# Sample rows' state products and the preamble moved between short-convolution pieces

## The chip, the cores and the metric

The kernel runs on the 8 cores of one Trainium2 chip, one program on all of them. Core b has prompt sequence b (2048 tokens) and 16 of the 128 sample rows, and no data pass between cores. The metric is the device time in microseconds of the slowest core; the median of three runs is shown, and one further execution was profiled.

## What is computed

Two layers and a final RMSNorm, on a prompt (zero initial state) and on one new token for each sample row (given state):

```python
q, k, v, g, a_low, hb, gate_b, gate_c, z_b = split(rmsnorm(x) @ w_in)      # layer 0
log_a = logsigmoid(a_low @ w_gate_up + b_gate_up) / 16
S_t = diag(a_t) S_{t-1} + k_t^T v_t;  o_t = q_t S_t                        # 4 heads, state 128 x 256 each
o = rmsnorm(o) * silu(g)
y = gate_b * dwconv3(gate_c * hb) * silu(z_b)                              # short convolution
x = x + concat(o, y) @ w_out
a, a_gate, z = split(rmsnorm(x) @ w_in_c + b_in)                           # layer 1
u = a * sigmoid(a_gate)
x = x + (silu(layernorm(dwconv31(u) + b)) * silu(z)) @ w_out_c + b_out
```

Every state is an output too: for each core 16 sample rows x 4 heads x 128 x 256 in f32, 8 MB read and 8 MB written.

## The kernel before

There are three stages. Each engine's instructions stand in one hand-written order, function by function (pe_..., act_..., dve_..., pool_..., sp_...), and the engines wait for each other by semaphores. POOL and SP also issue the DMAs, each in its order, so a wait on POOL holds up every DMA behind it. DMAs that cast f32 weights to bf16 are issued by POOL.

**Stage 1, short convolution** (P1SEQ, L40, and p1_steps, L251). The rows of x are normalised (n, m) and transposed on TensorE (x) into hT. A piece p c.b is channel block c (8 of 128 channels) by token block b (5 of 416, the last with the 16 sample rows): four groups of 8 matmuls (L721), for hb, gate_c, z and gate_b, into four PSUM banks of a ring of eight (r8). ACT copies hb out, applies silu to z and a tap; DVE does the other products and writes yT. P1SEQ lists the order up to p2.4; behind it come the 25 pieces p3.0 to p7.4. The weights of block c are one DMA of POOL into Wsc slot c mod 5 (pool_wsc, L568); for c of 5 and more POOL first waits until the pieces of block c-5 have read the slot.

**Stage 2, attention** (pe_P2, L921, and act_P2, dve_P2, pool_A, sp_A). A preamble for the sample rows (16) and for tile 0: gate codes (pe_low, pe_la), their cumulated decays (pe_b), q, k, v (pe_proj_s, pe_proj), transposes (pe_tqk), scores (pe_sc). Then 16 steps, one for each tile of 128 tokens, software-pipelined: step t has the outputs of tile t and the projections of tile t+1, and ends with the output projection of tile t, from yT with Wob (pe_out_y, L843) and from the attention output with Wot (pe_out_o, L853). SP loads the rows of x for the residual and stores the sum x1. PSUM banks 0 to 4 are a ring (r5); 5 and 6 hold the outputs, 7 the sample rows' (ob).

**Sample states.** State j is head j mod 4 of the sample pair j div 4, 256 KB, 32 in all. Steps 0 to 7 have four each, in two pairs. The path of one: POOL loads it into one of four slots s0r[j mod 4] (pool_s0, L578); ACT casts it to bf16 (act_cast, L1255); TensorE makes k^T v into a PSUM bank (L903) and adds q S to ob (L914), where it waits for the casts of both states of the pair (pe_state, L894); DVE updates the state in its slot (dve_state, L1644); POOL stores the slot (L610) and, when that has landed, loads state j+4 there. The loop, in pool_A:

```python
for j in range(32):
    pool.wait_ge(*is_read(("pd", j)))
    pool.dma_start(out=D["glas"][...], in_=s0b[j % 4]).then_inc(S("s0_dma%d" % (j % 4)), 16)
    if j < 28:
        pool_s0(j + 4)        # waits for S("s0_dma%d" % (j % 4)) >= 32 * (j // 4 + 1), then loads
    if j % 4 == 3 and j > 3:
        pool_h1(j // 4 - 1)
```

The rest of the sample rows' work is spread over steps 9 to 14. From step 8 on POOL adds the second layer's output bias to xt (pool_xb, L645) before x1 is stored; for the rows of steps 0 to 7 it adds the bias in stage 3 (pool_row, L652). pool_h1 (L639) scales the transposed input of layer 1.

**Stage 3, the Conformer layer** (pe_C and the others), is touched only where the bias was added.

Of the kernel before, what the change touches and what calls it, by code (L numbers as in the profile page):

```python
# [56 lines left out]
def build_nc():  # L57
# [100 lines left out]
    usT = sghr[:NS].rearrange("s a n -> s (a n)")  # L158
    aS = om[:, 0:256].bitcast(F32)
    qS = omTf[:, 0:128]  # L160
    s0r = sb("s0r", [128, 4, 512], F32, esG)
    s0b = [s0r[:, i, :].rearrange("p (h v) -> p h v", h=2) for i in range(4)]
    osb = s0r[:, 0, 0:256]
    sgs = s0r[:, 2, 0:256]
    bobp = [s0r[:, 1, :], s0r[:, 3, :]]
    snr = sb("snr", [128, 2, 512], BF16, esG)
    oms = snr[:, 0, 0:256]
    kms = [sb("kms%d" % i, [128, 2, 128], BF16, esG) for i in range(2)]
    vS = sb("vS", [128, 256], BF16, esG)
    kS = sb("kS", [128, 128], BF16, esG)  # L170
    aT = sb("aT", [128, 128], F32, esG)
    qT = sb("qT", [128, 128], BF16, esG)
    qaM = sb("qaM", [128, 16 * 129], BF16, esG)
    omTs = sb("omTs", [128, 2, 128], BF16, esG)
    modm = sb("modm", [128, 128], F32, esG)
# [244 lines left out]
    def sp_x1(t):  # L420
# [1627 lines left out]
```

## Time and profile before

| | us |
|---|---|
| median of 3 runs | 962.2 (961.48 to 962.33) |
| the profiled execution's own time | 963.81 |
| span of its slowest core, core 2 | 962.6 |
| spans of the other cores | 952.3 to 961.6 |
| TensorE busy in the span of core 2 | 876.9 (91%) |
| DVE, ACT, POOL busy | 513.8, 457.9, 266.5 |

All times in the profile count from the start of core 2's span. Busy time of TensorE is that of matmuls; its clock is the share that was granted, 1.0 being 2.4 GHz. A row in order of time says when a group of instructions began, how long it took, the engine and the line of the kernel, the tiles it wrote and read, how often (xN), and in square brackets how long the engine stood idle before it and what ended that. A DMA's row gives the time that its issue took on the engine; its landing is told apart.

### The profile page before, as it was taken

To read this page: it belongs to the slowest core of one execution; us is meant where nothing else is said; L and a number is where in the kernel's file an instruction comes from. 1 tells how busy PE (TensorE), PEld (TensorE's weight loads), DVE (VectorE), ACT (ScalarE), POOL (GpSimd) and SP (SyncE) were. 2 spreads that over 40 slices of the span, in tenths; PEclk is the share of its full clock that TensorE was granted. 3 is DMA by queue.
4 is the path that set the end of the run, shared out by engine and by line. 5 is a ranking of instruction groups with operands and counts; after the bars stand their busy time and mean duration, and the time that the engine had idled before them with its cause. 6 is when DMAs were issued, how large, how long until landed. Compare 5 with 4: busy or idle time off the path is not lost.

```text
span 962.6 us, 17318 instructions; the slowest of 8 cores (952.3 to 962.6 us)
## 1 busy us (share of the span) xinstructions
PE 876.9 (91%) x5393; PEld 464.6 (48%) x5447; DVE 513.8 (53%) x949; ACT 457.9 (48%) x941; POOL 266.5 (28%) x253
## 2 busy tenths in 40 slices
PE   2899999999878999999999999978999889999995
PEld 1555555555433444444444544434555555554542
DVE  3677656555535455555443433433355554357886
ACT  4554222222244666666566655533333334665664
POOL 3000100000021233333212211226465557634540
PEclk9999999999979899999999999989999999999998
DMA  9992299600036555545433232495597556645385
GB/s 233 231 177 45 33 166 171 113 1 1 1 94 147 142 175 162 157 154 154 121 88 74 70 99 72 105 169 152 173 181 191 131 154 178 183 129 150 80 315 221
DMA packets 98469, 129.82 MB, mean 135 GB/s; under 512 B 39615, under 2 KB 73935, under 8 KB 97325
## 3 DMA queue, kind: packets, MB, share of 16 engines
q1 hardware_dynamic: 84093, 83.89, 30.1%
q0 software_dynamic: 14288, 44.83, 23.7%
q8 instruction: 46, 0.75, 0.3%
q14 instruction: 42, 0.34, 0.1%
HBM read 109.42 MB, written 40.57 MB: 156 GB/s over the span
## 4 chain that ended last, share of the span: by engine, by line
PE 65%; ACT 13%; DMA 8%; DVE 6%; issue 6%; SPq 1%; ACTq 0%; POOL 0%; DVEq 0%; POOLq 0%
PE ps L721 19%; PE ps L780 10%; PE ps L1009 9%; PE ps L1056 6%; PE ps L859 5%; PE ps L851 5%; PE ps L1080 4%; PE ps L1024 3%; DMA sb_hT<-sb_xn 2%; DMA glas<-sb_s0r 2%; DMA sb_rr<-x 2%; ACT sb_rr L1158 1%; DMA sb_cc<-ud 1%; ACT sb_om L1226 1%; ACT sb_Sbf L1218 1%
## 5 line engine op out<-in xcount | busy, mean ns | idle before, releaser
L721 PE MATMUL ps<-sb_hT,sb_Wsc 128*128 128x416 bf16 (+1 forms) x1280 | 226.6, 340 | 1.2 <-DVE sb_hT L1480 1.2
L780 PE MATMUL ps<-sb_rr,sb_hT 128*128 128x512 bf16 x745 | 175.9, 386 | 5.8 <-ACT sb_sghr L1249 4.3
L721 PEld LDWEIGHTS ps<-sb_hT,sb_Wsc 128*128 128x128 bf16 x1280 | 125.7, 98 | 100.7 <-issue 4.6
L1009 PE MATMUL ps<-sb_hT,sb_rr 128*128 128x416 bf16 (+1 forms) x640 | 118.1, 347 | 9.2 <-DVE sb_cc L1745 9.2
L780 PEld LDWEIGHTS ps<-sb_rr,sb_hT 128*128 128x128 bf16 x768 | 74.6, 99 | 92.9 <-issue 15.9
L665 POOL TENSOR_TENSOR sb_cc<-sb_cc 128x640 bf16<-128x640 f32 x64 | 80.0, 1278 | 62.9 <-PE ps L1024 62.6
L581 POOL DMA_DIRECT2D sb_s0r<-sgla x32 | 23.1, 722 | 258.9 <-DVE sb_yT L1519 140.8
L1009 PEld LDWEIGHTS ps<-sb_hT,sb_rr 128*128 128x128 bf16 x640 | 63.3, 100 | 62.3 <-issue 15.9
L1745 DVE SCALAR_TENSOR_TENSOR sb_cc<-ps,sb_smalls,sb_cc 128x416 bf16<-128x416 f32 (+1 forms) x40 | 37.7, 946 | 56.2 <-ACT sb_cc L1392 56.2
L1392 ACT ACTIVATE sb_cc<-ps,sb_smalls 128x416 f32<-128x416 f32 (+1 forms) x40 | 24.1, 604 | 88.9 <-PE ps L1009 88.8
L1190 ACT ACT_TABLE_LOAD x15 | 19.2, 1283 | 88.6 <-PE ps L752 81.9
L851 PE MATMUL ps<-sb_Wob,sb_yT 128*128 128x512 bf16 x249 | 60.9, 387 | 0.4
L859 PE MATMUL ps<-sb_rr,sb_omTf 128*128 128x512 bf16 x247 | 59.4, 380 | 0.5
L1172 ACT ACTIVATE sb_szb<-ps 128x416 f32<-128x416 f32 (+1 forms) x40 | 20.6, 515 | 74.6 <-PE ps L721 74.6
L1056 PE MATMUL ps<-sb_hT,sb_rr 128*128 128x512 bf16 x249 | 55.5, 379 | 0.6 <-issue 0.3
L1614 DVE TENSOR_TENSOR sb_xt<-ps,sb_xt 128x512 f32<-128x512 f32 x32 | 22.1, 692 | 58.8 <-PE ps L859 58.8
L1505 DVE SCALAR_TENSOR_TENSOR sb_tb<-sb_ub,sb_smalls,sb_tb 128x416 f32<-128x416 f32 (+1 forms) x40 | 25.8, 645 | 48.9 <-ACT sb_tb L1174 48.9
L1170 ACT COPY sb_rr<-ps 128x416 f32<-128x416 f32 (+1 forms) x40 | 20.0, 500 | 60.5 <-PE ps L721 60.3
L1080 PE MATMUL ps<-sb_rr,sb_cc 128*128 128x512 bf16 x187 | 43.0, 390 | 3.4 <-POOL sb_cc L694 2.7
L643 POOL TENSOR_TENSOR sb_hT<-sb_hT,sb_smalls 128x1024 bf16<-128x1024 bf16 x16 | 30.4, 1901 | 55.8 <-DMA sb_hT<-sb_xn 55.7
L694 POOL TENSOR_TENSOR sb_cc<-sb_cc 128x512 bf16<-128x512 f32 x24 | 33.1, 1380 | 44.6 <-ACT sb_cc L1359 43.5
L1584 DVE SCALAR_TENSOR_TENSOR sb_Ut<-sb_Ut,sb_dec,ps 128x256 f32<-128x256 f32 x60 | 26.1, 477 | 32.6 <-PE ps L826 32.4
(256 smaller groups left out, 1342.7 us busy)
## 6 DMA issues: line engine op xcount, KB each, us to landing
sb_rr<-x SPq DMA_DIRECT2D x16, 512.0 KB, 16.9
sb_xt<-x SPq DMA_DIRECT2D x16, 512.0 KB, 4.8
sb_s0r<-sgla POOLq DMA_DIRECT2D x32, 256.0 KB, 3.5
glas<-sb_s0r POOLq DMA_DIRECT2D x32, 256.0 KB, 3.9
x1d<-sb_xt SPq DMA_DIRECT2D x16, 512.0 KB, 3.3
yd<-sb_cc SPq DMA_DIRECT2D x64, 128.0 KB, 5.3
sb_cc<-yd SPq DMA_DIRECT2D x32, 256.0 KB, 4.3
sb_Wsc<-w_sc POOLq DMA_DIRECT2D x7, 1024.0 KB, 31.6
```

The costliest lines, as they stand in the source:

```text
L643: pool.tensor_tensor(out=cols, in0=cols, in1=sm["g1T"].rearrange("p (k o) -> p k o", o=1).broadcast_to([128, 8, 128]), op=ALU.mult).then_i ...
L665: pool.tensor_tensor(out=Wcv[g % 8].rearrange("k m (p c) -> k (m p) c", p=8), in0=eye16.rearrange("k (o c) -> k o c", o=1).broadcast_to([1 ...
L694: pool.tensor_tensor(out=ycT[b][:, c, :], in0=sl[k % 2], in1=szc[u % 10][:, 512 * (b % 2):512 * (b % 2 + 1)], op=ALU.mult).then_inc(S("poo ...
L721: mm = pe.matmul(bk(key)[:, :n], Wsc[c % 5][:, g, kc, :], hT[:, kc, 416 * b:416 * b + n], start=(kc == 0), stop=(kc == 7))
L780: mm = pe.matmul(bk((nm, t))[:nt(t), :], hT[:, kc, col0(t):col0(t) + nt(t)], WG[nm][:, kc, :], start=(kc == 0), stop=(kc == 7))
L851: pe.matmul(bk(key)[:], yT[:, c, col0(t):col0(t) + 128], Wob[:, c, n * 512:(n + 1) * 512], start=(c == 0), stop=False)
L859: mm = pe.matmul(bk(key)[:], omTf[:, kc * 128:(kc + 1) * 128], Wot[:, kc, n * 512:(n + 1) * 512], start=False, stop=(kc == 7))
L1009: mm = pe.matmul(bk(key)[:, :n], Wab[c][:, kc, g, :], hT[:, kc, 416 * b:416 * b + n], start=(kc == 0), stop=(kc == 7))
L1024: mm = pe.matmul(bk(key)[:, 256 * i:256 * (i + 1)], Wcv[g % 8][:, m, :], X[c % 2][:, g % 8, 4 - m:260 - m], start=(m == 0), stop=(m == 4))
L1056: mm = pe.matmul(bk(key)[:], Wz[:, c, kc, :], hT[:, kc, 1024 * h + 512 * j:1024 * h + 512 * (j + 1)], start=(kc == 0), stop=(kc == 7))
L1080: mm = pe.matmul(bk(key)[:], ycT[b][:, c, 128 * p:128 * (p + 1)], Woc[:, c, n * 512:(n + 1) * 512], start=(c == 0), stop=(c == 7))
L1745: dve.scalar_tensor_tensor(out=uc[c % 2][:, :, 52 * b:52 * b + np_ // 8], in0=pa[:, :np_].rearrange("k (n p) -> k p n", p=8), scalar=bias, ...
```

## The change

The 25 pieces behind p2.4 get steps of other work between them: s0 to s3, the sample rows' preamble; t0 to t15, one pair of states each (TensorE's products, ACT's casts for the next pair, DVE's update); u0 to u3, the preamble of tile 0. PSUM bank 7 is then taken by ob, so the ring of these pieces has seven banks, and that of the attention steps six. Channel block 7's weights go to slot 0, as s0r and other tiles of the sample rows now lie where slots 2 to 4 and the convolution's temporaries were used until then. Wob and Wot are loaded in 16 chunks of 128 x 1024, one behind every second state. The sample rows' other work moves from steps 9 to 14 to steps 1 to 6, the us/up transposes into step 0, and POOL adds the bias in all steps (pool_row is gone). The matmuls, casts and updates themselves are the same ones. The diff, cut:

```diff
+p3.0 p3.1 p3.2 s0 p3.3 s1 p3.4 s2 p4.0 s3 p4.1 t0 p4.2 t1 p4.3 t2 p4.4 t3 p5.0 t4 p5.1 t5 p5.2 t6 p5.3 t7 p5.4 t8
+p6.0 t9 p6.1 t10 p6.2 t11 p6.3 t12 p6.4 t13 p7.0 t14 p7.1 t15 u0 p7.2 u1 p7.3 u2 p7.4 u3"""
+WSLOT = [0, 1, 2, 3, 4, 0, 1, 0]
+WIN = [0, 16, 16, 16, 16, 16, 32, 32]
...
+    s0r = sb("s0r", [128, 4, 512], F32, esS)
+    s0b = [s0r[:, i, :].rearrange("p (h v) -> p h v", h=2) for i in range(4)]
...
+    def r7(*keys):
+        for key in keys:
+            U.take(key, n7[0] % 7)
+            n7[0] += 1
+
+    UKEYS = [[("a", 0)], [("la", 0)], [("b", 0), ("bl", 0), ("q", 0), ("k", 0)],
+             [("tqk", 0), ("v0", 0), ("v1", 0), ("a", 1), ("sc", 0)]]
+    SKEYS = [[("a", 16)], [("la", 16), ("q", 16), ("k", 16)], [("pt2", 16)], [("v", 16), ("pt", 16)]]
...
+        U.take(key, (0, 1, 2, 3, 4, 7)[n5[0] % 6])
...
-        if t >= 8:
-            sp.wait_ge(S("pool_xb"), 2 * (t - 7))
+        sp.wait_ge(S("pool_xb"), 2 * (t + 1))
...
+                pool.wait_ge(*is_full(("P" + nm, c - 5 if c < 7 else 5, 4)))
         if c == 0:
             for g in (0, 2, 3, 1):
                 pool.dma_start(out=Wsc[0][:, g], in_=D["w_sc"][0, g]).then_inc(S("w0_in%d" % g), 16)
         else:
-            pool.dma_start(out=Wsc[c % 5][:], in_=D["w_sc"][c].rearrange("g p k n -> p g k n")).then_inc(S("wsc_in%d" % (c % 5)), 16)
+            pool.dma_start(out=Wsc[WSLOT[c]][:], in_=D["w_sc"][c].rearrange("g p k n -> p g k n")).then_inc(S("wsc_in%d" % WSLOT[c]), 16)
...
         pool_wsc(6)
+        for nm in ("hb", "gc", "zb", "gb"):
+            pool.wait_ge(*is_full(("P" + nm, 2, 4)))
+        for j in range(4):
+            pool_s0(j)
         pool.wait_ge(S("dve_xn"), 17)
         pool.dma_start(out=wg, in_=D["w_g"]).then_inc(S("w_in_g"), 16)
-        pool_wsc(7)
-        pool.dma_start(out=Wob[:], in_=D["w_ob"]).then_inc(S("w_in_ob"), 16)
-        pool.dma_start(out=Wot, in_=D["w_ot"]).then_inc(S("w_in_ot"), 16)
-        pool.wait_ge(S("dve_y"), 40)
-        for j in range(4):
-            pool_s0(j)
-        for j in range(4):
-            pool.dma_start(out=xos[32 * j:32 * j + NS, :], in_=D["xs"][:, 256 * j:256 * (j + 1)]).then_inc(S("xs_row"), 16)
         for j in range(32):
             pool.wait_ge(*is_read(("pd", j)))
             pool.dma_start(out=D["glas"][2 * (j // 4):2 * (j // 4) + 2, j % 4].rearrange("s d v -> d s v"), in_=s0b[j % 4]).then_inc(S("s0_dma%d" % (j % 4)), 16)
             if j < 28:
                 pool_s0(j + 4)
-            if j % 4 == 3 and j > 3:
-                pool_h1(j // 4 - 1)
-        pool_h1(7)
-        pool.wait_ge(S("s0_dma1"), 32 * 8)
-        pool.wait_ge(S("s0_dma3"), 32 * 8)
+            if j % 2 and j < 17:
+                pool.dma_start(out=Wob[:, j // 2], in_=D["w_ob"][:, j // 2]).then_inc(S("w_in_ob"), 16)
+            if j % 2 and j >= 17:
+                pool.dma_start(out=Wot[:, j // 2 - 8], in_=D["w_ot"][:, j // 2 - 8]).then_inc(S("w_in_ot"), 16)
+            if j == 17:
+                pool_wsc(7)
+        for j in range(4):
+            pool.dma_start(out=xos[32 * j:32 * j + NS, :], in_=D["xs"][:, 256 * j:256 * (j + 1)]).then_inc(S("xs_row"), 16)
+        for i in range(4):
+            pool.wait_ge(S("s0_dma%d" % i), 32 * 8)
         for n in range(2):
-            pool.dma_start(out=bobp[n], in_=D["bobc"][:, 512 * n:512 * (n + 1)]).then_inc(S("s0_dma%d" % (2 * n + 1)), 16)
-        pool.wait_ge(S("s0_dma1"), 32 * 8 + 16)
-        pool.wait_ge(S("s0_dma3"), 32 * 8 + 16)
-        for t in range(8, 13):
+            pool.dma_start(out=bobp[n][:], in_=D["bobc"][:, 512 * n:512 * (n + 1)]).then_inc(S("bobp_in"), 16)
+        pool.wait_ge(S("bobp_in"), 32)
+        for t in range(13):
...
-    def pool_row(q):
-
-        pool.wait_ge(*xo_in(q))
-        pool.tensor_tensor(out=xo[q], in0=xo[q], in1=bobc, op=ALU.add).then_inc(S("pool_row"), 1)
...
+                pe_samples(c)
+            elif kind == "t":
+                pe_state(2 * c)
+            elif kind == "u":
+                pe_first(c)
...
+    def pe_samples(i):
+
+        if i == 0:
+            pe_low(16)
+        elif i == 1:
+            pe_la(16)
+            pe_proj_s("q")
+            pe_proj_s("k")
+        elif i == 2:
+            pe.wait_ge(*is_read(("q", 16)))
+            pe.wait_ge(*is_free(("pt2", 16)))
+            pe.transpose(bkb(("pt2", 16))[:, 0:128], qS[:], identb[:]).then_inc(*fills(("pt2", 16)))
+        elif i == 3:
+            pe_proj_s("v")
+            pe.wait_ge(*is_read(("la", 16)))
+            pe.wait_ge(*is_free(("pt", 16)))
+            pe.transpose(bk(("pt", 16))[:, 0:128], aS[:], identf[:]).then_inc(*fills(("pt", 16)))
+
+    def pe_first(i):
+
+        if i == 0:
+            pe_low(0)
+        elif i == 1:
+            pe_la(0)
+        elif i == 2:
+            pe_b(0)
+            pe_proj(0, "q")
+            pe_proj(0, "k")
+        elif i == 3:
+            pe_tqk(0)
+            pe_proj(0, "v0")
+            pe_proj(0, "v1")
+            pe_low(1)
+            pe_sc(0)
...
+            elif kind == "t" and c < 15:
+                act_cast(2 * c + 2)
+                act_cast(2 * c + 3)
+            elif kind == "u":
+                act_first(c)
...
+        if j == 0:
+            for nm in ("hb", "gc", "zb", "gb"):
+                act.wait_ge(*is_full(("P" + nm, 3, 4)))
...
+    def act_us():
+
+        act.wait_ge(*is_read("ob"))
         for half in range(2):
             act.wait_ge(*is_full(("us", half)))
             act.copy(out=usT[:, half * 512:(half + 1) * 512], in_=bk(("us", half))[:16, :]).then_inc(*reads_out(("us", half)))
         act.wait_ge(*is_full(("up", 0)))
         act.copy(out=ustT[:], in_=bk(("up", 0))[:16, 0:128]).then_inc(*reads_out(("up", 0)))
+
+    def act_P2():
+        act.wait_ge(S("dve_y"), 40)
+        for i in range(4):
+            act.wait_ge(S("s0_dma%d" % i), 32 * 8)
         for t in range(16):
             nx = t < 15
             if nx:
                 act_front1(t + 1)
+            if t == 0:
...
+            elif kind == "t":
+                dve_state(2 * c)
+                dve_state(2 * c + 1)
+                if c % 2 and c < 12:
+                    dve_kms(c // 2 + 2)
+            elif kind == "u":
+                dve_first(c)
...
-            dve.wait_ge(S("pool_row"), q + 1)
+            dve.wait_ge(*xo_in(q))
```

## Rows read from the trace of the kernel before

**Rows 1.** Spans and mean granted clock of the cores: the slowest one.

```profile
core 2: 962.6 us, clock 0.973
```

**Rows 2.** TensorE in order of time: start us, us, line, tiles, count [idle before].

```profile
119.77 142.13 PE L721 MATMUL ps<-sb_hT,sb_Wsc 128*128 128x400 bf16 x814
...
272.78 6.29 PE L780 MATMUL ps<-sb_rr,sb_hT 128*128 128x512 bf16 x16
...
286.60 0.38 PE L752 MATMUL ps<-sb_wgu,sb_aaug 128*128 128x512 bf16 x1 [0.79 <-ACT sb_sghr L1305]
...
477.28 0.38 PE L752 MATMUL ps<-sb_wgu,sb_aaug 128*128 128x512 bf16 x1
...
605.61 0.38 PE L752 MATMUL ps<-sb_wgu,sb_aaug 128*128 128x512 bf16 x1
...
656.51 3.79 PE L1009 MATMUL ps<-sb_hT,sb_rr 128*128 128x416 bf16 x12 [4.04 <-DVE sb_cc L1745]
```

**Rows 3.** Windows: width, busy us of PE, PEld, DVE, ACT, POOL; clock, DMA share, GB/s.

```profile
150.00:175.00 25.00, 25.00 (x145) 13.96 (x143) 15.40 (x34) 6.70 (x13) 0.00 (x0) 1.00 1.02 171
262.00:287.20 25.20, 16.15 (x183) 8.80 (x187) 9.93 (x25) 8.62 (x20) 4.83 (x8) 0.73 0.30 86
520.00:541.00 21.00, 20.56 (x123) 10.27 (x123) 8.84 (x18) 12.34 (x30) 4.38 (x3) 1.00 0.27 76
541.00:563.50 22.50, 22.07 (x183) 11.61 (x184) 9.00 (x18) 12.42 (x30) 4.39 (x3) 1.00 0.26 71
```

**Rows 4.** POOL in order of time; a DMA's row is its issue.

```profile
122.86 0.75 POOL L576 DMA_DIRECT2D sb_Wsc<-w_sc  x1 [4.12 <-PE ps L721]
...
322.17 0.70 POOL L581 DMA_DIRECT2D sb_s0r<-sgla  x1 [2.81 <-DMA glas<-sb_s0r]
...
341.37 1.91 POOL L643 TENSOR_TENSOR sb_hT<-sb_hT,sb_smalls 128x1024 bf16<-128x1024 bf16 x1
343.21 0.75 POOL L610 DMA_DIRECT2D glas<-sb_s0r  x1
346.48 0.72 POOL L581 DMA_DIRECT2D sb_s0r<-sgla  x1 [2.51 <-DMA glas<-sb_s0r]
347.20 0.73 POOL L610 DMA_DIRECT2D glas<-sb_s0r  x1
352.39 0.72 POOL L581 DMA_DIRECT2D sb_s0r<-sgla  x1 [4.46 <-DMA glas<-sb_s0r]
...
490.30 1.15 POOL L619 DMA_DIRECT2D sb_s0r<-bobc  x2 [0.46 <-issue]
...
855.24 1.28 POOL L694 TENSOR_TENSOR sb_cc<-sb_cc 128x512 bf16<-128x512 f32 x1 [21.52 <-ACT sb_cc L1359]
```

**Rows 5.** Who waited for whom: us in total, times, longest us.

```profile
POOL sb_s0r L581 <- DMA glas<-sb_s0r: 118.1, 28, 13.7
```

**Rows 6.** TensorE in order of time, around one pair of states.

```profile
346.52 0.39 PE L903 MATMUL ps<-sb_vS,sb_kms 32*128 32x256 bf16 x4
...
347.17 3.63 PE L780 MATMUL ps<-sb_rr,sb_hT 128*128 128x512 bf16 x15
```

**Rows 7.** DMA issues (KB each, median us to landing) and landings of state stores, loads.

```profile
sb_Wob<-w_ob POOLq DMA_DIRECT2D x1, 2048.0 KB, 50.4
sb_rr<-w_ot POOLq DMA_DIRECT2D x1, 2048.0 KB, 62.0
...
DMA to landing us min/median/max: 2.6/3.9/13.9
...
DMA to landing us min/median/max: 3.0/3.5/7.4
```

**Rows 8.** The lines of ACT's casts and DVE's state updates: ns min/median/max, first and last start.

```profile
L1260 ACT CAST sb_snr<-sb_s0r x32: 617/630/651, 284.8 to 461.0; 128x512 bf16<-128x512 f32 x32
...
L1650 DVE SCALAR_TENSOR_TENSOR sb_s0r<-sb_s0r,sb_aT,ps x64: 473/476/483, 287.8 to 464.6; 128x256 f32<-128x256 f32 x64
```

**Rows 9.** A window behind an idle stretch of TensorE; columns as in rows 3.

```profile
656.50:660.30 3.80, 3.79 (x13) 1.77 (x14) 0.73 (x1) 0.00 (x0) 1.07 (x1) 0.58 0.62 180
```

More of the change, by code:

```diff
@@ L144, in build_nc @@
     esB.close()
+    esS = ExitStack()
+    sb("pad0", [128, 4096], F32, esS)
+    s0r = sb("s0r", [128, 4, 512], F32, esS)
+    s0b = [s0r[:, i, :].rearrange("p (h v) -> p h v", h=2) for i in range(4)]
+    qaM = sb("qaM", [128, 16 * 129], BF16, esS)
+    snr = sb("snr", [128, 2, 512], BF16, esS)
+    kms = [sb("kms%d" % i, [128, 2, 128], BF16, esS) for i in range(2)]
+    qkp = sb("qkp", [128, 128], F32, esS)
+    sb("pad1", [128, 120 + 2048 + 2768], F32, esS)
+    vS = sb("vS", [128, 256], BF16, esS)
+    kS = sb("kS", [128, 128], BF16, esS)
+    aT = sb("aT", [128, 128], F32, esS)
+    qT = sb("qT", [128, 128], BF16, esS)
+    qS = sb("qS", [128, 128], BF16, esS)
+    aS = sb("aS", [128, 128], F32, esS)
+    esS.close()
+    qk = rr[:, 17240:17241]
+    augS = rr[:, 17248:17264].bitcast(BF16)
     esG = ExitStack()
+    Ut = sb("Ut", [128, 4, 256], F32, esG)
+    Sbf = sb("Sbf", [128, 4, 256], BF16, esG)
+    om = sb("om", [128, 1024], BF16, esG)
     qkT = sb("qkT", [128, 8, 128], BF16, esG)
@@ L157, in build_nc @@
     sgh = [sghr[:, i, :] for i in range(2)]
[L158 to L175, printed above, removed]
+    vbf.append(sb("vbf1", [128, 1024], BF16, esG))
+    xn1 = sb("xn1", [128, 1024], BF16, esG)
+    eb = sb("eb", [128, 512], F32, esG)
+    enb = sb("enb", [128, 512], F32, esG)
     aaug = sb("aaug", [128, 128], BF16, esG)
-    dec = [sb("dec%d" % i, [128, 4], F32, esG) for i in range(3)]
+    dec3 = sb("dec", [128, 3, 4], F32, esG)
+    dec = [dec3[:, i, :] for i in range(3)]
     ossq = sb("ossq", [128, 4], F32, esG)
@@ L255, in p1_steps @@
             yield s[0], v[0], v[-1]
-        for c in range(3, 8):
-            for b in range(5):
-                yield "p", c, b
+    n7 = [0]
+    def r7(*keys):
[5 more added lines that the diff above has]
+    SKEYS = [[("a", 16)], [("la", 16), ("q", 16), ("k", 16)], [("pt2", 16)], [("v", 16), ("pt", 16)]]
     P1NO, HOUT = {}, {}
@@ L676, in pool_C @@
                 pool.dma_start(out=Woc[:, g // 4 - 6], in_=D["w_oc"][:, g // 4 - 6]).then_inc(S("woc_in"), 16)
-            if 39 <= g < 63 and g % 8 == 7:
-                pool_row(g // 8 - 4)
-        for q in range(3, 8):
-            pool_row(q)
         pool.wait_ge(S("out_ccs"), 48)
@@ L1184, in act_P1, with act_samples, act_first @@
                 act_piece(c, b)
+            elif kind == "s":
+                act_samples(c)
+            elif kind == "t" and c < 15:
[3 more added lines that the diff above has]
+                act_first(c)
+    def act_samples(i):
+        if i == 1:
+            act_front1(16)
+            act.activation(out=bk(("la", 16))[:, 0:128], in_=bk(("la", 16))[:, 0:128], func=AF.Ln, bias=one_t[:, 0:1]).then_inc(S("act_l1s"), 1)
+            act.wait_ge(S("act_l1s"), 1)
+            act.activation(out=aS[:], in_=bk(("la", 16))[:, 0:128], func=AF.Exp, scale=-1.0 / 16).then_inc(*reads_out(("la", 16)))
+        elif i == 2:
+            act.wait_ge(*is_full(("pt2", 16)))
+            act.copy(out=qT[:], in_=bkb(("pt2", 16))[:, 0:128]).then_inc(*reads_out(("pt2", 16)))
+            act_cast(0)
+            act_cast(1)
+        elif i == 3:
+            act.wait_ge(*is_full(("v", 16)))
+            act.copy(out=vS[:], in_=bk(("v", 16))[:, 0:256]).then_inc(*reads_out(("v", 16)))
+            act.wait_ge(*is_full(("pt", 16)))
+            act.copy(out=aT[:], in_=bk(("pt", 16))[:, 0:128]).then_inc(*reads_out(("pt", 16)))
+    def act_first(i):
+        if i == 1:
+            act_front1(0)
+        elif i == 2:
+            act_front2(0)
+        elif i == 3:
+            act_v(0, 0)
+            act_v(0, 1)
     def act_front1(t):
@@ L1262, in act_x1 @@
     def act_x1(t):
-        no = t if t < 12 else t + 1
+        no = t if t < 4 else t + 1
         for half in range(2):
@@ L1654, in dve_P2, with dve_first @@
+    def dve_first(i):
+        if i == 0:
+            dve.tensor_scalar(out=trib16[:], in0=trib[:], scalar1=-1.0 / 16, scalar2=None, op0=ALU.mult).then_inc(S("dve_trib"), 1)
+            dve_low(0)
+        elif i == 2:
+            dve_qe(0)
+            dve_ke(0)
+        elif i == 3:
+            dve_tqk(0)
+            dve_low(1)
+            dve_sc(0)
     def dve_P2():
         dve.wait_ge(S("dve_y"), 40)
-        dve.wait_ge(S("consts_in"), 48)
-        dve.tensor_scalar(out=trib16[:], in0=trib[:], scalar1=-1.0 / 16, scalar2=None, op0=ALU.mult)
@@ L1682, in dve_P2 @@
-        dve_low(1)
-        dve_sc(0)
+        for i in range(4):
+            dve.wait_ge(S("s0_dma%d" % i), 32 * 8)
+        dve.wait_ge(S("dve_qk"), 1)
+        dve.wait_ge(*is_full("ob"))
+        dve.scalar_tensor_tensor(out=osb[:], in0=vS[:], scalar=qk, in1=bk("ob")[:, 0:256], op0=ALU.mult, op1=ALU.add).then_inc(*reads_out("ob"))
+        dve.tensor_copy(out=modm[:].rearrange("p (o c) -> p o c", o=4), in_=eye32[:].rearrange("p (o c) -> p o c", o=1).broadcast_to([128, 4, 32])).then_inc(S("dve_modm"), 1)
```

251 lines of the change are left out of this document (100 added, 151 removed).

## The prediction

> **What bounds the kernel now.** I read the spans of the cores first: core 2 ends last, at 962.6 us [rows 1], and its profile is the one used here. Then TensorE's instructions in order of time, to see where it stands still. In the short-convolution stage it doesn't: its matmuls, L721, run on without a gap for 142 us, to 261.9 [rows 2], and in the table of windows it is busy 25.00 of 25.00 us at the full granted clock [rows 3]. The pieces of channel block 2 end at 122.86, where POOL's wait for them ends [rows 4], so the 25 pieces behind take 139.0 us, 5.56 each. After them TensorE loses time twice. The preamble, from 261.9 to the first gate product at 286.60 [rows 2], is 24.7 us with 16.15 of busy time at a mean clock of 0.73 [rows 3]. And the eight steps with states take 190.7 us (286.60 to 477.28), the six behind them 128.3 (to 605.61) [rows 2]: 23.8 us against 21.4.
>
> Next I asked what paces the steps with states, and read POOL's instructions in order of time. POOL runs one loop there: store state j, wait until it has landed, load state j+4 into the same slot, store j+1. Its rows stand one behind the other [rows 4]: 0.73 us for the store's issue, a wait, 0.72 for the load's issue. By the list of waits these are 118.1 us in 28 times, 4.2 each [rows 5]. So a state costs the loop some 5.65 us, and a step of four some 23: in these steps POOL's loop is as long as TensorE's work. That is what the change disturbs.
>
> **The change, part by part.** The sum is made against the profiled execution, 963.8 us (span 962.6 and 1.2 around it); it lies 1.6 over the median of the three runs, 962.2, and the 1.6 are taken off at the end.
>
> Preamble. Removed: 24.7 us. Of its 16.15 busy us, 16 large matmuls took 6.29 at the low clock [rows 2] where 15 take 3.63 at the full one [rows 6]; so it would be some 13.3 us at full clock. The us/up transposes, 1.1 (an estimate from their share of it), stay, in step 0; 12.2 us move between pieces, where the clock is full. No row shows the entry into step 0 after the change, where the first mask and gate follow the last products: 1 us, between 0 and 5.
>
> State products. Both matmul groups of a pair take 0.65 us (346.52 to 347.17 [rows 6]); 16 pairs make 10.4, behind pieces, where nothing on TensorE hides them. Preamble and products together: -24.7 + 12.2 + 1.1 + 1 + 10.4 = 0.
>
> Attention steps. Of the six steps without states 3.0 us belong to other sample products (half of it the output product, 22.07 against 20.56 busy [rows 3]), which only move to earlier steps; a bare step is (128.3 - 3.0) / 6 = 20.9. Eight steps at 20.9 instead of 190.7: -23.5 us. The bias additions that POOL gains in steps 0 to 7 fall on an engine that loses the loop there; the store of x1 and, behind it in SP's queue, the next row's load now wait for them in all steps, as they did in steps 8 to 15, whose length I use.
>
> The loop. It moves with the states, from steps of 23 us with four states each to pieces with two each, and its order on POOL stays: the load of j+4 still waits for the landing of j, in the same four slots. TensorE needs 5.56 + 0.65 = 6.2 us from one pair to the next. POOL needs, for a pair, the issues of two stores and two loads (2.9), that of one chunk of output weights, which every odd j now adds (0.6, half of 1.15 [rows 4]), and two waits. No row shows these waits with that chunk on the queue and without SP's traffic. Below: a store with no load just ahead of it, behind L643's 1.91 us, waits 2.5 [rows 4]. Above: both at the mean, 4.2 [rows 5], and the whole of a chunk once, 1.5 (Wot lands 12.1 us behind Wob [rows 7], 2048 KB, so 256 KB take 1.5). I take 2.9 for the store behind a load alone, nearest to the 2.81 of a quiet stretch [rows 4], since SP issues nothing in this stage; and 3.9 for the one behind the chunk, some of whose 1.5 passes during issues. A pair: 2.9 + 0.6 + 2.9 + 3.9 = 10.3 us; its ends are 8.5 and 13.4.
>
> So the loop sets the pace, not TensorE. Pair 0 stands behind piece p4.1, pair 15 behind p7.1; the loads for pair 15 go out after 14 turns: 14 x 10.3 = 144.2. Around them lie the update of pair 0 on DVE, behind that piece's own work (4, an estimate; one update is 0.48 [rows 8]), channel block 7's weights, which stand in the same queue once (1 MB at the chunk's rate: 6), the last load's landing (3.3; the median is 3.5 [rows 7]) and two casts (1.2 [rows 8]): 158.7 us from pair 0 to pair 15. TensorE's own work there is 15 x 6.2 = 93.3, so **it stands still for 65.4 us.** It can't run past, as the product with the cast state is ahead of the next piece in its order; queued behind it are pieces p4.2 to p7.1. ACT waits for the load ahead of the next piece's copies; behind these wait DVE's taps and, with them, the next state's update.
>
> Covered, at no cost: the first four loads go out at some 124 us behind at most 4 MB of weights, 24 us at 171 GB/s [rows 3], and pair 0 comes after 160. Channel block 7's weights go out nine pairs in, five turns before their use. The last output chunk goes out behind pair 15, some 26 us of pieces and tile-0 work ahead of step 0; without that cover it would cost up to 8. The POOL additions taken out of the second layer (L655) give nothing: POOL then stands idle for 21.52 us until ACT delivers [rows 4].
>
> The Trainium skill, DMA: Bandwidth & Descriptors, section Anatomy of one DMA, puts a transfer at 2.0 us and its bytes over 436 GB/s; by that estimate a store of 256 KB takes 2.6 us, a pair 8.7, and the sum would be some 22 us lower. The trace's fastest store agrees, with 2.6; its median is 3.9 [rows 7].
>
> **Sum**: 963.8 + 0 - 23.5 + 65.4 - 1.6 = 1004 us. With 8.5 us per pair, and 3 less for block 7's weights, it is 976; with 13.4 it is 1048.
>
> **Rivals.** *The loop is hidden after all* (faster). With SP silent a store would land so soon that a pair takes no longer than TensorE's 6.2 us; then the sum is 963.8 - 23.5 - 1.6 = 939. It decides from a pair of 7.3 us downward, where the stall, 14 x 7.3 + 14.5 - 93.3, is as long as the steps' gain; that takes waits of 1.9 us each. For it: in this stage the DMA engines have nothing else to do but the chunks. Against it: none of the 32 stores landed sooner than 2.6 us [rows 7].
>
> *The clock stays down* (slower still). After 4.04 us without work TensorE's granted clock was 0.58 in the 3.8 us that followed, the lower level (1.2 GHz) for most of them [rows 2, 9]. In my forecast it stands still some 4 us in each turn, and the slow part of the next piece passes inside the next stall. Were the clock down for whole pieces, a turn would be 2 x 6.2 = 12.4 us of TensorE work, longer than the loop's, and the stall's place would be taken by 15 x 6.2 = 93 us more: 1032. Against it: in that row the clock was low for less than the length of one piece. The Trainium skill, TensorE: Matmul & The Clock Gate, section HAM oscillation, tells of bursts between waits that each begin slowly; the row agrees.
>
> *It comes out even*: a pair happens to take about 7.3 us.
>
> **How the numbers follow.** About 0.2%, 2 us, is what a measurement of this kernel can tell from no change. Loop-bound at 8.5 to 13.4 us per pair: 0.81, at 1004 us. Clock down: 0.09. Hidden: 0.08. Even: 0.02. So faster 0.08, same 0.02, slower 0.90. The range leaves out the hidden case and the upper end of the likeliest one, where both waits have all of SP's traffic and the chunk: 974 to 1036, with the clock rival inside.
>
> **What would show it.** Right: in the changed profile POOL's loads wait for the store's landing 28 times, one behind the other, from about 168 to 320 us; TensorE waits some 4 us for ACT's cast of a state in each turn from pair 2 on; the first attention step begins some 65 us later than 286.6; and steps take 21 us from the first on. Wrong: POOL waiting for the state's update instead, so that the loop has room; TensorE without stalls from p4.2 to p7.1; or steps that still take 23 us.

## The result, and the profile after

The changed kernel took 1007.42 and 1004.15 us, the kernel before 962.2, 961.48 and 962.33: slower, by a ratio of 1.0449 (95% interval 1.041 to 1.0489). 1004 was forecast. In some executions, two of the changed kernel's four among them, one die of the chip ran at a lower clock and was slower than the other, whatever the kernel; these are left out, or the other die's cores alone are used, which is then said. The profiled execution is the one of 1007.42 us; its slowest core, read here against [rows 1]:

```profile
core 1: 1006.1 us, clock 0.956
```

GpSimd's queue in order of time (in the rows GpSimd is POOL, VectorE DVE, ScalarE ACT, SyncE SP, TensorE PE) shows the loop in its new place: store of a state (L629), wait, load into the same place (L604), store, wait, load, one piece of output weights (L633, later L635).

```profile
179.09 0.72 POOL L604 DMA_DIRECT2D sb_s0r<-sgla  x1 [2.84 <-DMA glas<-sb_s0r]
179.80 0.57 POOL L633 DMA_DIRECT2D sb_Wob<-w_ob  x1
180.34 0.73 POOL L629 DMA_DIRECT2D glas<-sb_s0r  x1
186.16 0.72 POOL L604 DMA_DIRECT2D sb_s0r<-sgla  x1 [5.09 <-DMA glas<-sb_s0r]
186.88 0.71 POOL L629 DMA_DIRECT2D glas<-sb_s0r  x1
190.50 0.72 POOL L604 DMA_DIRECT2D sb_s0r<-sgla  x1 [2.91 <-DMA glas<-sb_s0r]
191.29 0.55 POOL L633 DMA_DIRECT2D sb_Wob<-w_ob  x1
191.83 0.71 POOL L629 DMA_DIRECT2D glas<-sb_s0r  x1
...
267.64 0.75 POOL L599 DMA_DIRECT2D sb_Wsc<-w_sc  x1
268.37 0.72 POOL L629 DMA_DIRECT2D glas<-sb_s0r  x1
282.01 0.72 POOL L604 DMA_DIRECT2D sb_s0r<-sgla  x1 [12.91 <-DMA glas<-sb_s0r]
```

Read two starts of the same kind: first stores of a pair stand at 180.34 and 191.83, 11.5 us apart (from 171.71 to 256.62, eight turns, 10.6 each). Nowhere in these rows does GpSimd wait for a state's update: each pause is a store on its way. Behind channel block 7's weights (L599) one wait is 12.91 us. The list of waits sums it up, and shows who passes it on; it answers to [rows 5].

```profile
POOL sb_s0r L604 <- DMA glas<-sb_s0r: 109.3, 27, 12.9
```
```profile
ACT sb_snr L1333 <- DMA sb_s0r<-sgla: 123.6, 28, 12.0
```
```profile
PE ps L969 <- ACT sb_snr L1333: 52.6, 14, 11.1
```

TensorE in order of time, with the products of a pair (L958 for k^T v, L969 with the cast state) and the piece behind them (L735), answers to [rows 2, 6]:

```profile
173.84 0.40 PE L969 MATMUL ps<-sb_snr,sb_qaM 128*32 128x256 bf16 x4
174.17 5.80 PE L735 MATMUL ps<-sb_hT,sb_Wsc 128*128 128x416 bf16 x32
179.90 0.39 PE L958 MATMUL ps<-sb_vS,sb_kms 32*128 32x256 bf16 x4
184.59 0.61 PE L969 MATMUL ps<-sb_snr,sb_qaM 128*32 128x256 bf16 x4 [4.30 <-ACT sb_snr L1333]
185.13 8.01 PE L735 MATMUL ps<-sb_hT,sb_Wsc 128*128 128x400 bf16 x32
...
336.96 0.39 PE L958 MATMUL ps<-sb_vS,sb_kms 32*128 32x256 bf16 x4
...
367.49 0.38 PE L807 MATMUL ps<-sb_wgu,sb_aaug 128*128 128x512 bf16 x1
```

The first two pairs follow each other in 6.4 us, as the first four places are full. From pair 2 on TensorE stands still and each piece behind a stall is slow: 8.01 us for 32 matmuls, where 32 took 5.80 ahead of the stall. The last pair is at 336.96, the first attention step (L807) at 367.49 in place of 286.60.

All cores show the same. The table has means over cores, from the starts of these instructions in each core's trace, in us; "steps 0 to 13" runs from the start of step 0 to that of step 14, the third stage from the first convolution product to the end, with 40.6 us (within 0.4) between the two in every kernel. E3 and E4 are means of die 0 alone, for which before has 313.3 in the third stage and a span of 957.9; E6's die 0 alone has 122.0 and, in the third stage, 306.0.

| | pair 0 to 15 | first step at | steps 0 to 13 | third stage | span |
|---|---|---|---|---|---|
| before | 174.6 | 286.6 | 318.2 | 311.8 | 957.3 |
| after | 163.7 | 360.8 | 292.8 | 302.4 | 996.8 |
| E5, clock kept up | 164.4 | 359.2 | 292.9 | 303.6 | 996.0 |
| E4, pieces ahead | 153.8 | 348.3 | 292.8 | 303.2 | 984.8 |
| E2, row additions back | 162.8 | 359.1 | 292.7 | 310.4 | 1002.9 |
| E3, before, rows late | 175.0 | 287.9 | 318.4 | 306.1 | 953.4 |
| E6, loads on SyncE | 121.2 | 315.2 | 293.0 | 308.5 | 957.1 |
| E8, other order | 121.8 | 316.9 | 292.7 | 304.2 | 954.6 |
| E7, eight places | 96.1 | 288.4 | 292.8 | 303.4 | 925.3 |

So the mean core's 39.5 us are +74.2 ahead of the first step, -25.4 in the steps, and -9.4 in the third stage. The last had been costed at nothing.

### The profile page after: what moved, and what is told of

Read it like the earlier page. It is cut to its first block, busy times and chain, and to the rows that moved or that the text cites. A ratio compares the mean times of both kernels' runs of the same rounds, so it can differ in the third digit from the quotient of the medians.

```text
span 1006.1 us, 17425 instructions; the slowest of 8 cores (989.4 to 1006.1 us)
## 1 busy us (share of the span) xinstructions
PE 894.0 (89%) x5447; PEld 468.1 (47%) x5447; DVE 503.2 (50%) x949; ACT 466.1 (46%) x947; POOL 275.9 (27%) x275
## 4 chain that ended last, share of the span: by engine, by line
PE 62%; DMA 15%; DVE 7%; issue 6%; ACT 6%; POOL 2%; DVEq 0%; SPq 0%; ACTq 0%; POOLq 0%
PE ps L835 16%; DMA glas<-sb_s0r 11%; PE ps L1044 11%; PE ps L735 10%; PE ps L914 5%; PE ps L906 5%; PE ps L1091 5%; PE ps L1059 3%; PE ps L1115 2%; DMA sb_hT<-sb_xn 2%; DMA sb_rr<-x 2%; POOL sb_s0r L604 1%; ACT sb_rr L1193 1%; DVE sb_cc L1868 1%; DVE sb_rr L1894 1%
## 5 line engine op out<-in xcount | busy, mean ns | idle before, releaser
L735 PE MATMUL ps<-sb_hT,sb_Wsc 128*128 128x416 bf16 (+1 forms) x1280 | 252.8, 362 | 2.7 <-DVE sb_hT L1538 2.7
L735 PEld LDWEIGHTS ps<-sb_hT,sb_Wsc 128*128 128x128 bf16 x1280 | 131.1, 104 | 120.3 <-issue 36.7
L835 PE MATMUL ps<-sb_rr,sb_hT 128*128 128x512 bf16 x768 | 171.5, 379 | 1.1 <-ACT sb_rstd L1355 1.1
L1044 PE MATMUL ps<-sb_hT,sb_rr 128*128 128x416 bf16 (+1 forms) x640 | 114.7, 341 | 4.2 <-DVE sb_cc L1817 4.2
L673 POOL TENSOR_TENSOR sb_xt<-sb_xt,sb_bobp 128x512 f32<-128x512 f32 x30 | 37.4, 1267 | 238.5 <-DVE sb_xn L1690 238.5
L1333 ACT CAST sb_snr<-sb_s0r 128x512 bf16<-128x512 f32 x32 | 19.6, 620 | 124.0 <-DMA sb_s0r<-sgla 123.6
L1551 DVE TENSOR_TENSOR sb_ub<-ps,sb_rr 128x416 f32<-128x416 f32 (+1 forms) x40 | 23.5, 588 | 94.0 <-ACT sb_rr L1205 85.8
L604 POOL DMA_DIRECT2D sb_s0r<-sgla x32 | 23.0, 719 | 120.8 <-DMA glas<-sb_s0r 109.3
L969 PE MATMUL ps<-sb_snr,sb_qaM 128*32 128x256 bf16 x64 | 8.3, 345 | 52.6 <-ACT sb_snr L1333 52.6
L1115 PE MATMUL ps<-sb_rr,sb_cc 128*128 128x512 bf16 x192 | 41.9, 379 | 2.8 <-POOL sb_cc L708 2.5
L1659 DVE SCALAR_TENSOR_TENSOR sb_om<-ps,sb_rso,sb_sghr 128x256 bf16<-128x256 f32 x64 | 26.7, 478 | 34.7 <-ACT sb_sghr L1319 34.7
```

Source lines behind the costliest of these rows:

```text
L604: pool.dma_start(out=s0b[j % 4], in_=D["sgla"][2 * (j // 4):2 * (j // 4) + 2, j % 4].rearrange("s d v -> d s v")).then_inc(S("s0_dma%d" % ...
L673: pool.tensor_tensor(out=half, in0=half, in1=bobc[:, 512 * n:512 * (n + 1)] if t == 15 else bobp[n][:], op=ALU.add).then_inc(S("pool_xb"), 1)
L735: mm = pe.matmul(bk(key)[:, :n], Wsc[WSLOT[c]][:, g, kc, :], hT[:, kc, 416 * b:416 * b + n], start=(kc == 0), stop=(kc == 7))
L835: mm = pe.matmul(bk((nm, t))[:nt(t), :], hT[:, kc, col0(t):col0(t) + nt(t)], WG[nm][:, kc, :], start=(kc == 0), stop=(kc == 7))
L1044: mm = pe.matmul(bk(key)[:, :n], Wab[c][:, kc, g, :], hT[:, kc, 416 * b:416 * b + n], start=(kc == 0), stop=(kc == 7))
L1115: mm = pe.matmul(bk(key)[:], ycT[b][:, c, 128 * p:128 * (p + 1)], Woc[:, c, n * 512:(n + 1) * 512], start=(c == 0), stop=(c == 7))
```

## Experiments

**E5: is it the clock?** Sixteen matmuls on resident data, their result unused, are added to each pair from the third on, ahead of the state products:

```diff
+        if j0 >= 4:
+            for r in range(16):
+                pe.matmul(bk(("pd", j0 + r % 2))[:], identb[:], hT[:, r % 8, 0:512], start=True, stop=True)
```

> The changed kernel with 16 additional matmuls of 512 columns, 3.5 us, ahead of each pair's state products from pair 2 on; their result is overwritten. They fill most of TensorE's wait, so that its clock stays at the higher level. Theory (POOL's loop sets the turn, and the slow part of a piece passes inside the next stall): the granted clock of the stretch rises to 0.97 or more, the pieces take 5.6 to 5.8 us each, and the time stays within 6 us of the changed kernel's. Rival (the lowered clock is on the path): the time falls by 10 to 25 us, the 26 us that the matmuls of the pieces have gained in busy time.

Measured: 999.21 to 1003.6 us, ratio to before 1.0386 (1.033 to 1.0442). The same window of core 1 in after and in E5, where pair 15 stands some 10 us earlier in it on this core (width, then busy time and count of PE, PEld, DVE, ACT and POOL; granted clock, DMA share, GB/s):

```profile
167.00:337.00 170.00, 119.15 (x604) 56.27 (x604) 74.31 (x184) 38.96 (x72) 48.97 (x72) 0.80 0.44 112
```
```profile
167.00:337.00 170.00, 153.18 (x868) 75.64 (x866) 79.30 (x198) 41.97 (x77) 53.40 (x80) 0.97 0.47 123
```

TensorE was busy for 34 us more and was granted 0.97 of the full clock in place of 0.80, and pair 0 to 15 took 164.4 us against 163.7, in the means over the cores. GpSimd's waits for landings are there as before, against 109.3:

```profile
POOL sb_s0r L604 <- DMA glas<-sb_s0r: 103.7, 27, 11.2
```

So the slow pieces cost next to nothing: the time they lose is the next stall's. The test has a bound, as the added matmuls take time themselves: from pair 1 to pair 2, where nothing is waited for, a turn of E5 takes 9.8 us in place of 6.4, so a gain could have shown down to some 9.8 us a turn and not below.

**E4: the weights' pieces.** All 4 MB of output weights go out ahead of the loop, none in it:

```diff
         pool.dma_start(out=wg, in_=D["w_g"]).then_inc(S("w_in_g"), 16)
+        pool.dma_start(out=Wob[:], in_=D["w_ob"]).then_inc(S("w_in_ob"), 16)
+        pool.dma_start(out=Wot, in_=D["w_ot"]).then_inc(S("w_in_ot"), 16)
...
-            if j % 2 and j < 17:
-                pool.dma_start(out=Wob[:, j // 2], in_=D["w_ob"][:, j // 2]).then_inc(S("w_in_ob"), 16)
-            if j % 2 and j >= 17:
-                pool.dma_start(out=Wot[:, j // 2 - 8], in_=D["w_ot"][:, j // 2 - 8]).then_inc(S("w_in_ot"), 16)
```

> The changed kernel with Wob and Wot loaded whole ahead of the state loop, so that no chunk stands in the queue ahead of every second store; channel block 7's weights stay in the loop. Theory (a chunk costs its issue, 0.6 us, and some 1.4 us of the next store's wait): a turn falls from 10.6 to 8.6 to 9.2 us, pair 0 to pair 15 from 170 to some 142, and the time by 20 to 30 us. Rival (the waits are the stores' own time, and the chunk passes beside them): a fall below 10 us, the 14 issues alone.

Measured: 990.44 us at best; the stretch takes 153.8 us on die 0, 9.9 less than the mean of after. The theory's 20 to 30 us didn't come; by size it is the rival, little more than the pieces' issues. But the rows of core 0, GpSimd's and then TensorE's, show two effects of opposite sign:

```profile
169.12 0.73 POOL L631 DMA_DIRECT2D glas<-sb_s0r  x1 [41.34 <-DVE sb_s0r L1715]
184.49 0.73 POOL L604 DMA_DIRECT2D sb_s0r<-sgla  x1 [14.63 <-DMA glas<-sb_s0r]
185.22 0.71 POOL L631 DMA_DIRECT2D glas<-sb_s0r  x1
188.81 0.72 POOL L604 DMA_DIRECT2D sb_s0r<-sgla  x1 [2.88 <-DMA glas<-sb_s0r]
```
```profile
177.30 0.39 PE L956 MATMUL ps<-sb_vS,sb_kms 32*128 32x256 bf16 x4
192.68 0.61 PE L967 MATMUL ps<-sb_snr,sb_qaM 128*32 128x256 bf16 x4 [14.99 <-ACT sb_snr L1331]
193.22 7.18 PE L733 MATMUL ps<-sb_hT,sb_Wsc 128*128 128x400 bf16 x32
200.33 0.39 PE L956 MATMUL ps<-sb_vS,sb_kms 32*128 32x256 bf16 x4
```

The first store is behind the 4 MB and is waited for 14.63 us: Wot, issued at 127.21, lands 56.0 us later, at 183.2, and the load behind the wait starts at 184.49. So pair 2 to pair 3 takes 23.0 us, where after has 10.7 on the same core: 12.3 lost once. From pair 3 to pair 15 the starts of L956 give 119.2 us, those of after 138.6: 19.4 less in 12 turns, 1.6 each. That is the prediction's price for a piece (0.6 of issue, 1.0 of wait); sending them ahead where E4 does moves the bytes in front of the first store.

**E2: the row additions.** In after, GpSimd adds the output bias in all steps and no longer in the third stage. E2 gives the additions back: steps 0 to 7 without, and the third stage with the eight row additions of before (three among the tap products, five behind):

```diff
+            if 39 <= g < 63 and g % 8 == 7:
+                pool_row(g // 8 - 4)
+        for q in range(3, 8):
+            pool_row(q)
         pool.wait_ge(S("out_ccs"), 48)
```

> The changed kernel with the bias of steps 0 to 7 given back to the third stage: POOL's eight additions of 128 x 1024 among the tap products and behind them, none in steps 0 to 7. Theory (these additions hold up DVE's sample-tap products, and TensorE waits for DVE's next gate product twice): the third stage is 6 to 10 us longer again, some 311 instead of 302, the longest tap product takes over 4 us instead of 1.7, and the time rises by 5 to 10 us. Rival (the third stage's gain comes from elsewhere, for example from the cores' drift against each other): within 3 us of the changed kernel.

Measured: 1008.12 to 1017.49 us, ratio 1.0485 (1.0404 to 1.0566), an interval that overlaps that of after, so the whole time doesn't decide. The third stage does: it is back at 310.4 us, 8.0 of the 9.4. What is left is no more than the 1.8 by which E4, E5, E7 and E8, without these additions, and after differ among themselves. The steps don't change (292.7), so their new additions there are free, as forecast.

**E3: which of them.** The kernel before, with only the three additions among the tap products moved behind these:

```diff
-            if 39 <= g < 63 and g % 8 == 7:
-                pool_row(g // 8 - 4)
-        for q in range(3, 8):
+        for q in range(8):
             pool_row(q)
```

> The kernel before with one thing moved: the three of GpSimd's eight row additions that stand among the 64 tap products stand behind them with the other five. Theory (these three additions of 2.3 us hold up VectorE's own products at L1770, whose longest took 4.65 us while one ran, and the tap products behind them, and so TensorE's convolution): the third stage, 311.8 us in the mean of the cores before, falls by 5 to 9 us, the kernel to 953 to 958 us, and the waits of the convolution's first products for VectorE's tap products fall from 9.2 us on core 1 to 4 or less. Rival (it is the five behind the taps, or the later store of their rows, that cost): the third stage stays within 2 us of 311.8 and the kernel within 0.3% of before.

Measured, on die 0: the third stage 306.1 us against 313.3 (-7.2), and the mean span of die 0 is 951.9 to 955.3 us in five of six runs, against 954.8 to 965.0 in six of before's seven. The 313.3 is from an earlier execution; of the kernels that were run beside E3, die 0 of E1 and E6, which have no such additions in this stage, takes 306.5 and 306.0 us there, so E3 has the whole gain. The three among the taps are the cost, and it is paid on VectorE. In the kernel before, core 0, first VectorE and GpSimd, then TensorE, in order of time:

```profile
751.89 4.63 DVE L1770 TENSOR_TENSOR sb_cc<-sb_cc 128x480 f32<-128x480 f32 x1
...
757.20 0.94 DVE L1745 SCALAR_TENSOR_TENSOR sb_cc<-ps,sb_smalls,sb_cc 128x416 bf16<-128x416 f32 x1
```
```profile
748.12 4.96 POOL L665 TENSOR_TENSOR sb_cc<-sb_cc 128x640 bf16<-128x640 f32 x4
753.03 0.59 POOL L676 DMA_DIRECT2D sb_rr<-w_oc  x1
753.65 2.35 POOL L655 TENSOR_TENSOR sb_rr<-sb_rr 128x1024 f32<-128x1024 f32 x1
```
```profile
758.29 7.36 PE L1009 MATMUL ps<-sb_hT,sb_rr 128*128 128x416 bf16 x32 [2.58 <-DVE sb_cc L1745]
...
782.58 7.36 PE L1009 MATMUL ps<-sb_hT,sb_rr 128*128 128x416 bf16 x32 [2.57 <-DVE sb_cc L1745]
```

VectorE's product of the samples (L1770), 0.65 us at its shortest, starts at 751.89 and ends at 756.52; the row addition L655 runs from 753.65 to 756.00. The product ends 0.5 us behind the addition: by these times it stood still through a tap product's end and the whole addition. VectorE's next gate (L1745) is late, TensorE stands 2.58 us for it, and its next piece takes 7.36 in place of 5.68 (a row of E2 below). This happens twice; the third addition starts behind the last of VectorE's sample products. Twice 2.6 + 1.7 is 8.6; in E2's rows, where one of the two pieces keeps 5.68, it is 6.8. That is about what E3 and E2 measure (7.2 and 8.0). This product's durations (min/median/max, ns) in after and in E3, both core 0, have lost the long end, and E2's have it again, as have TensorE's waits there:

```profile
L1842 DVE TENSOR_TENSOR sb_cc<-sb_cc x8: 650/1188/1950, 753.1 to 816.2; 128x480 f32<-128x480 f32 x8
```
```profile
L1768 DVE TENSOR_TENSOR sb_cc<-sb_cc x8: 645/1179/1753, 708.4 to 771.3; 128x480 f32<-128x480 f32 x8
```
```profile
L1853 DVE TENSOR_TENSOR sb_cc<-sb_cc x8: 649/1195/4655, 750.0 to 818.6; 128x480 f32<-128x480 f32 x8
```
```profile
796.16 5.68 PE L1055 MATMUL ps<-sb_hT,sb_rr 128*128 128x416 bf16 x32 [2.60 <-DVE sb_cc L1828]
...
818.79 7.25 PE L1055 MATMUL ps<-sb_hT,sb_rr 128*128 128x416 bf16 x32 [2.60 <-DVE sb_cc L1828]
```

All eight cores show the same: in before and in E2 two waits of 2.57 to 2.62 us for the gate and a longest product of 4.63 to 4.67, in after and in E3 no such wait and a longest product of 1.95. One wait at the start of the stage, ahead of all tap products, is in every kernel (1.55 to 6.05 us); on core 1 of E3 it is 6.05, so there the waits didn't fall to the 4 us that were expected.

The Trainium skill, SBUF — State Buffer, section Who interferes with whom, states it as a rule: a VectorE instruction with two SBUF inputs contends with a GpSimd instruction that reads SBUF. The trace agrees, with 4.63 us for a product of 0.65. Which of the two has to wait isn't settled by these rows: the product started 1.76 us ahead of the addition and waited all the same, while the addition took its usual 2.35.

**E1, eight places for the states** (after, with four more in the room of Wot's last four pieces, so that the load behind store j is that of j+6 and waits for store j-2; these four pieces follow the loop):

```diff
-            if j < 28:
-                pool_s0(j + 4)
+            if 2 <= j < 26:
+                pool_s0(j + 6)
```

> The kernel after with eight places for the states instead of four, so that the load behind store j waits for store j-2 and not for the store issued just before it. Theory (GpSimd's queue stands still at each load until the store just issued has landed, 109 us in 27 waits, and everything else waits for it): these waits fall to under 20 us in all, pair 0 to pair 15 falls from 163.7 us (mean over the cores) to 95 to 120, and the kernel to 935 to 965 us, that is, to no more than before. Rival 1 (the transfers themselves are too slow for the pace, whoever waits for them): the wait only moves to ScalarE's cast, and the stretch stays above 145 us, the kernel at 985 or more. Rival 2 (the round of cast, product, update and store issue sets the pace, as it seems to where the weights' pieces were issued ahead): the stretch ends between, at 125 to 145 us, the kernel at 965 to 985.

Measured: 943.93 us at best, and pair 0 to 15 in 96.3 us. On die 0 the mean span is 927.3 to 928.6, against the same 954.8 to 965.0 of before. The first theory holds: the transfers were fast enough for the pace, and only waited for at the wrong place.

**E6, the loads on SyncE.** Four places; SyncE's queue, which has nothing to do there, issues the 32 loads:

```diff
-            if j < 28:
-                pool_s0(j + 4)
...
+        for j in range(32):
+            sp_s0(j)
         sp.wait_ge(S("dve_y"), 40)
```

> The kernel after, four places as in it, with the 32 state loads issued by SyncE, which has nothing else to do in this stretch; each still waits for the store that left its place, but GpSimd's queue, with the stores and the weights' pieces, waits for no landing any more. Theory (it is the standing queue that costs, since the stores of the next steps and the weights' pieces stand behind the wait): most of the stall goes, pair 0 to pair 15 takes 100 to 125 us, the kernel 940 to 970. Rival (a place is simply away too long: a store of 4.2 us and a load of 3.2 behind it, with the cast, the product and the update, come to more than the two pairs' own 11.7 us): SyncE waits in GpSimd's stead, the stretch stays at 140 or more, and the kernel at 980 to 1005. If this run and the one with eight places both come to the same low time, the standing queue is the cause and not the number of places.

Measured: 964.13 to 970.09 us, pair 0 to 15 in 121.2, inside the theory's bounds. 42 of the 67 us are gone, with each load still waiting for the same store:

```profile
SPq L607 <- DMA glas<-sb_s0r: 143.8, 26, 46.7
```

The wait is on SyncE now (46.7 of it ahead of the first store), where nobody stands behind it. But the stretch doesn't come down to the 96 us of eight places, so the standing queue isn't the whole cause. Of the 25 us over E7, 11 lie in one turn, that from pair 10 to pair 11, while channel block 7's weights are on their way (on core 1 from 234.0 to 247.1 us): 17.5 us against 6.4 in E7, in the means over the cores. The rest I put down to the way of a place (store, then load, then cast), which can be longer than two pairs; E8, with the same four places, comes to the same length, but it wasn't measured by itself. The Trainium skill, DMA: Bandwidth & Descriptors, section Issuing engines are not separate DMA queues, says that issuing from several engines saves only the sequencer's time to start a transfer. Two loads' issues per pair, 1.4 us, would be some 20 us here; the run gave 42, since the wait ahead of an issue moved with it.

**E8, the order alone.** Everything stays on GpSimd, with four places; a pair's issues are store, store, piece, load, load:

```diff
             pool.wait_ge(*is_read(("pd", j)))
             pool.dma_start(out=D["glas"][2 * (j // 4):2 * (j // 4) + 2, j % 4].rearrange("s d v -> d s v"), in_=s0b[j % 4]).then_inc(S("s0_dma%d" % (j % 4)), 16)
-            if j < 28:
-                pool_s0(j + 4)
...
+            if j % 2 and j < 28:
+                pool_s0(j + 3)
+                pool_s0(j + 4)
```

> The kernel after, four places and all on GpSimd's queue, with the order of a pair's issues alone changed: store, store, weights' piece, load, load in place of store, load, store, load, piece. A pair then waits for the landing of one store behind two other issues, and the second load's wait runs beside the first's. Theory (in series, each of the two waits of a pair keeps the next issue back): the two waits of a pair, 4.4 and 2.9 us, become one of 2 to 4 us, so a pair takes 7.0 to 8.5 us in place of 10.3, pair 0 to pair 15 takes 115 to 140 us in place of 163.7, and the kernel 955 to 985 us. Rival (what a pair costs is the way of a place, store and load one behind the other, wherever they stand in the queue): since both loads are issued later than before, a pair takes as long as in after or longer, the stretch 155 us or more, and the kernel 1000 to 1010.

Measured: 959.65 to 968.66 us, ratio to before 0.999 (0.9968 to 1.0013): three moved lines give back the whole loss. GpSimd's queue, core 1, in order of time, and its wait and TensorE's in the list:

```profile
184.09 1.50 POOL L629 DMA_DIRECT2D glas<-sb_s0r  x2 [2.58 <-DVE sb_s0r L1718]
185.58 0.57 POOL L631 DMA_DIRECT2D sb_Wob<-w_ob  x1
187.25 0.71 POOL L604 DMA_DIRECT2D sb_s0r<-sgla  x1 [1.10 <-DMA glas<-sb_s0r]
188.58 0.72 POOL L604 DMA_DIRECT2D sb_s0r<-sgla  x1 [0.62 <-DMA glas<-sb_s0r]
192.01 1.50 POOL L629 DMA_DIRECT2D glas<-sb_s0r  x2 [2.71 <-DVE sb_s0r L1718]
```
```profile
POOL sb_s0r L604 <- DMA glas<-sb_s0r: 35.9, 22, 10.9
```
```profile
PE ps L970 <- ACT sb_snr L1334: 21.5, 11, 5.7
```

The two waits of this pair are 1.10 and 0.62 us, not 4 to 5 and 2.9, less than I had expected: the first store lands during three issues, and the second beside it. GpSimd now waits for VectorE's update, with room; 35.9 us of waits for landings replace 109.3.

**E7, the eight places against before, in five rounds:**

> The kernel with eight places a second time, word for word, against the kernel before in five rounds, for an interval on the ratio: 0.955 to 0.975 if what the first run showed (die 0: 928 us in the mean of its cores against 960 before, -32; pair 0 to pair 15 in 96.3 us) holds. That is the prediction's own sum with the stall taken out: -23.5 of the attention steps and -7 to -9 of the third stage. If the first figure was the chip's, the ratio is 0.98 or more.

Measured: 931.6 to 936.59 us against 960.24 to 966.78 in 14 of before's 15 runs, ratio 0.97 (0.967 to 0.9729): the version that beats both kernels. On core 1 GpSimd now issues store, load, store, load without a pause between them and waits for VectorE's update instead, and one wait of 1.5 us for a cast is left in TensorE's list:

```profile
182.89 0.72 POOL L634 DMA_DIRECT2D glas<-sb_rr  x1 [2.99 <-DVE sb_rr L1725]
183.60 0.72 POOL L607 DMA_DIRECT2D sb_s0r<-sgla  x1
184.31 0.71 POOL L634 DMA_DIRECT2D glas<-sb_rr  x1
185.01 0.72 POOL L607 DMA_DIRECT2D sb_s0r<-sgla  x1
```
```profile
PE ps L977 <- ACT sb_snr L1341: 1.5, 1, 1.5
```

## Why the prediction was right, and where it was not

The time lies in the range and the loop's wait was the cause, but one step failed and one term was too small. By its own steps, on the cores' means:

- *Preamble and state products, 0.* With the stall taken out (E7) the first step begins at 288.4 us, against 286.6: +1.8.
- *Attention steps, -23.5.* -25.4.
- *The stall, +65.4.* From pair 0 to 15 it is 163.7 - 96.1 = 67.6 us; the prediction had 158.7 - 93.3 (15 x 6.2 is 93.0). A turn was put at 10.3 and is 10.6; channel block 7's weights were put at 6, and their turn is 20.2, 9.6 more than another. From pair 15 to the first step after takes 31.3 us and E7 27.0: 4.3 more, put at none; the last wait for a cast and pieces at the low clock lie there. With 0.5 ahead of pair 0 it is 72.4, so 7.0 more than the step gave: the term was undersized, and its mechanism is the one seen.
- *The additions taken out of the third stage, "give nothing".* This step failed: -9.4 us (8.0 in E2, 7.2 in E3). It reasoned that GpSimd stands idle behind them. That is so of the five at the end; but of the three among the tap products two hold up a product of VectorE, and through it TensorE. I asked what GpSimd's own queue does next and not what other engine it blocks while it runs.
- The rows of the parts add up: 1.8 + 72.4 - 25.4 + 0.1 - 9.4 = +39.5; forecast was +41.9 ahead of the 1.6 of the profiled run. The missed gain and the stall's excess nearly cancel, so that the total came out so close is in part luck.

Rivals. *The clock stays down* falls to E5: its clock was up, and the time was not shorter. *Hidden* needed waits of 1.9 us in the order as it is; on core 1 the shortest is 2.39, and most lie between 2.8 and 5.1. But its sum, 939, was near what the change gives without the stall: E7 has 933 on a chip where before has 963.5, with the 9.4 that neither sum had. *Even* came true only in E8, for another kernel.

## What to carry over

When a step moves, carry its queue with it: list what stands behind each wait on that queue, and compare the turn of the queue with the new pace, not the old one. Here a wait for one's own transfer cost least when other issues stood between the two; reordering (E8) or a few more places (E7) changed more than the position of the work. And an operation on GpSimd can be paid for by VectorE, so its idle time alone doesn't price it.

## What the hardware showed unexpectedly

An addition of 2.35 us on GpSimd stretched a 0.65 us product on VectorE to 4.63. A store of 256 KB sent behind 4 MB on the same queue was waited for 14.63 us, where the others of that core were waited for 2.4 to 4.5, but for one of 10.4 behind the 1 MB of channel block 7's weights. And 224 added matmuls on TensorE cost 0.7 us in 164, as they stood where it would have waited.
